# Two sequences per core: halves of the recurrent block beside halves of the feed-forwards, in one ordered chain between attentions

### Which function is being tuned?

```python
def rglru_mixer(x, w_in, conv_w, conv_b, gate_w, gate_b, a_param, w_out):   # width 1280, 10 blocks of 128
    y_br, x_br = jnp.split(x @ w_in, 2, axis=-1)
    y_br = jax.nn.gelu(y_br)
    xc = causal_dwconv(x_br, conv_w, conv_b)                                # 4 taps
    g = sigmoid(einsum('bsnc,gncd->gbsnd', blocks(xc), gate_w) + gate_b)
    log_a = -8.0 * g[0] * softplus(-a_param)
    a, mult = exp(log_a), sqrt(-expm1(2.0 * log_a))
    h = scan over time of h = a * h + mult * g[1] * xc
    return (h * y_br) @ w_out

def conv_ffn(x, w_in, conv_w, conv_b, w_out):                               # D_FF 3072
    a, b = jnp.split(x @ w_in, 2, axis=-1)
    a = causal_dwconv(a, conv_w, conv_b)                                    # 3 taps
    return (jax.nn.gelu(a) * b) @ w_out

def reference(x, ...):
    h = x
    h = h + rglru_mixer(rmsnorm(h), ...);  h = h + conv_ffn(rmsnorm(h), ...)
    h = h + nsa_mixer(rmsnorm(h), ...);    h = h + conv_ffn(rmsnorm(h), ...)
    return rmsnorm(h)
```

### What was edited?

The sequence of 2048 tokens is cut into two halves of 1024, and each half of the recurrent block or of a feed-forward is a unit. What lies between two attentions becomes one chain of such halves: a half of the recurrent block is put beside a half of a feed-forward, also that of the sequence before. For two sequences the chains are: recurrent half (0,0) alone, feed-forward 0 half 0 with recurrent half (0,1), feed-forward 0 half 1; attention; feed-forward 1 half 0, feed-forward 1 half 1 with recurrent half (1,0), feed-forward 0 half 0 with recurrent half (1,1), feed-forward 0 half 1; attention; feed-forward 1 in two halves and the final norm. Conv edges and the scan's state pass between halves in small tiles (fseam, lseam, carry). At build time a list scheduler lays the operations of a chain into one fixed order for each engine and picks the PSUM pair of each TensorE tile. Buffers change: both kinds of stage now have their own at the same time, l_r, l_ig, l_m and l_xcb are single instead of double, f_act and f_wo six instead of eight, f_act half as long; weights of a stage are fetched once for each half. The conv of the feed-forward reads PSUM, and its second evacuation (f_apad) is gone. The final norm writes in place into hT, and stores and the next loads go by halves of the sequence. The stage functions of before (lru_tensor, ffn_tensor and the like, with their fixed tile orders) are removed; what ScalarE and the rest of VectorE run for one tile is the same as before, with the waits renumbered.

```diff
-    K.xo = K.xn[:].rearrange("p k t -> p (k t)").bitcast(F32).rearrange("p (b k t) -> p b k t", b=2, k=KC)
...
+        K.l_win = [sb("l_win%d" % i, [128, KC, 256], BF16) for i in range(2)]
+        K.f_win = [sb("f_win%d" % i, [128, KC, 256], BF16) for i in range(2)]
+        K.f_wo = [sb("f_wo%d" % i, [128, D], BF16) for i in range(6)]
+        f_act = [sb("f_act%d" % i, [128, HT], BF16) for i in range(6)]
+        K.f_act = [t[:] for t in f_act]
+        K.f_ac = [sb("f_ac%d" % i, [128, HT]) for i in range(2)]
         K.l_gw = [sb("l_gw%d" % i, [128, 2, 128], BF16) for i in range(2)]
         K.l_wo = [sb("l_wo%d" % i, [128, D], BF16) for i in range(6)]
-        K.l_xcb = [sb("l_xcb%d" % i, [128, HT], BF16) for i in range(2)]
-        K.l_win = [sb("l_win%d" % i, [128, KC, 256], BF16) for i in range(2)]
-        hy = sb("l_hy", [128, 8, NT], BF16)
+        hy = sb("l_hy", [128, 8, HT], BF16)
         K.l_hy = [hy[:, i] for i in range(8)]
-        for_norms(hy[:, 2:4].rearrange("p b t -> p (b t)"), 0, 1)
-        K.l_y = [sb("l_y%d" % i, [128, HT]) for i in range(3)]
-        K.l_xc = [sb("l_xc%d" % i, [128, HT]) for i in range(4)]
-        K.l_r = [sb("l_r%d" % i, [128, HT]) for i in range(2)]
-        K.l_ig = [sb("l_ig%d" % i, [128, HT]) for i in range(2)]
-        K.l_m = [sb("l_m%d" % i, [128, HT]) for i in range(2)]
-    with contextlib.ExitStack() as ph:
-        sb = on(ph)
-        K.f_wo = [sb("f_wo%d" % i, [128, D], BF16) for i in range(8)]
-        K.f_win = [sb("f_win%d" % i, [128, KC, 256], BF16) for i in range(2)]
-        K.f_act = [sb("f_act%d" % i, [128, NT], BF16) for i in range(8)]
-        K.f_apad = [sb("f_apad%d" % i, [128, 2 + NT]) for i in range(2)]
-        K.f_ac = [sb("f_ac%d" % i, [128, HT]) for i in range(3)]
-        sb("f_gap", [128, 3600])
-        for_norms(sb("f_norm", [128, 4096], BF16)[:], 2, 4)
+        K.l_xc = [sb("l_xc%d" % i, [128, HT]) for i in range(2)]
+        K.l_xcb = sb("l_xcb", [128, HT], BF16)
+        K.l_yg = sb("l_yg", [128, HT])
+        K.l_r = sb("l_r", [128, HT])
+        K.l_ig = sb("l_ig", [128, HT])
+        K.l_m = sb("l_m", [128, HT])
+        K.carry = sb("carry", [128, LN])
+        K.lseam = sb("lseam", [128, LN, 3])
+        K.fseam = sb("fseam", [128, FJ, 2])
+        for_norms(sb("h_norm", [128, 3072], BF16)[:], 1, 0, 1, 2, 4)
...
+class Half:
+    def __init__(self, F, R, norms):
+        self.F, self.R, self.norms = F, R, norms
+        self.Z = 2 * (2 * F[0] + F[1]) + F[2] if F else None
+        self.N = 2 * R[0] + R[1] if R else None
+class Chain:
+    def __init__(self, halves):
+        self.halves = halves
+        self.order, self.pair = chain_order(halves)
+        self.norms = [key for h in halves for key in h.norms]
+def make_chains(nseq):
+    def first(s):
+        out = [(s - 1, 4, 2), (s - 1, 4, 3)] if s else []
+        return [Half((s, 0, 0), (s, 1), out + [(s, 0, 2), (s, 0, 3), (s, 1, 2), (s, 1, 3)]), Half((s, 0, 1), None, [(s, 2, 0), (s, 2, 1)])]
+    chains = [Chain([Half(None, (0, 0), [(0, 0, 0), (0, 0, 1), (0, 1, 0), (0, 1, 1)])] + first(0))]
+    for s in range(nseq):
+        after = [Half((s, 1, 0), None, [(s, 3, 2), (s, 3, 3)])]
+        if s + 1 < nseq:
+            after += [Half((s, 1, 1), (s + 1, 0), [(s, 4, 0), (s, 4, 1), (s + 1, 0, 0), (s + 1, 0, 1), (s + 1, 1, 0), (s + 1, 1, 1)])] + first(s + 1)
+        else:
+            after += [Half((s, 1, 1), None, [(s, 4, 0), (s, 4, 1)]), Half(None, None, [(s, 4, 2), (s, 4, 3)])]
+        chains.append(Chain(after))
+    return chains
...
+GROUP = [range(0, 4), range(4, 10)]
+WEIGHT = {
+    "a": ("PE", 346), "b": ("PE", 346), "o": ("PE", 174), "x": ("PE", 346), "y": ("PE", 346), "r": ("PE", 45), "i": ("PE", 45),
+    "lo": ("PE", 220), "ss": ("PE", 45),
+    "tap": ("ACT", 121), "gelu": ("ACT", 105), "ltap": ("ACT", 121), "cast": ("ACT", 105), "tr": ("ACT", 111), "ti": ("ACT", 111),
+    "gates": ("ACT", 490), "lgelu": ("ACT", 105), "sq": ("ACT", 105), "ln": ("ACT", 260),
+    "conv": ("DVE", 280), "times": ("DVE", 125), "res": ("DVE", 125), "lconv": ("DVE", 430), "intake": ("DVE", 125),
+    "scan": ("DVE", 370), "hy": ("DVE", 125), "lres": ("DVE", 125), "xn": ("DVE", 550),
+    "fin": ("POOL", 60), "fout": ("POOL", 60), "lin": ("POOL", 60), "lgate": ("POOL", 60), "lout": ("POOL", 60), "fetch": ("SP", 2000)}
+TABLE = {"gelu": "gg", "lgelu": "gg", "tr": "gg", "ti": "gg", "gates": "es", "ln": "ne"}
+HASTE = {"times": 100, "res": 150, "lres": 0, "conv": 100, "gelu": 100, "tap": 150, "tr": 50, "lconv": -100, "hy": 150, "lgelu": -100, "gates": -50,
+         "x": 50, "r": 150, "cast": -100, "xn": 50, "ti": 200, "intake": -50, "sq": -50}
...
+        if half.R:
+            old = max([q for q in range(h) if halves[q].R], default=None)
+            def was(kind, n, *more):
+                return (kind, h, n) + more if n >= 0 else (kind, old, n + LN) + more
+            for n in range(LN):
+                op(("lin", h, n), was("y", n - 2))
+                op(("lgate", h, n), was("i", n - 2))
+                op(("lout", h, n), ("lo", h, 0, 7) if n >= 6 else ("lo", old, 1, 7))
+                op(("x", h, n), ("lin", h, n), was("i", n - 2), *x_there)
+                op(("ltap", h, n), ("x", h, n), was("intake", n - 2))
+                op(("lconv", h, n), ("ltap", h, n))
+                op(("cast", h, n), ("lconv", h, n), was("i", n - 1))
+                op(("r", h, n), ("cast", h, n), ("lgate", h, n))
+                op(("i", h, n), ("r", h, n))
+                op(("y", h, n), ("i", h, n))
+                op(("tr", h, n), ("r", h, n), was("hy", n - 1))
+                op(("ti", h, n), ("i", h, n), ("tr", h, n))
+                op(("gates", h, n), ("ti", h, n))
+                op(("intake", h, n), ("ti", h, n))
+                op(("lgelu", h, n), ("y", h, n), was("hy", n - 1), ("gates", h, n))
+                op(("scan", h, n), ("gates", h, n), ("intake", h, n))
+                op(("hy", h, n), ("scan", h, n), ("lgelu", h, n), ("lo", h, 0, 7) if n >= 8 else ("lo", old, 1, 7))
+                for G in range(2):
+                    if n == GROUP[G][-1]:
+                        for i in range(8):
+                            op(("lo", h, G, i), ("hy", h, n), ("lout", h, n))
+                            op(("lres", h, G, i), ("lo", h, G, i))
+        for k, (s, gi, tt) in enumerate(half.norms):
+            if gi == 1:
+                norm(h, k, ("lres", h, 1, 4 * (tt % 2) + 3))
+        if half.F:
+            def prior(kind, j):
+                return (kind, h, j) if j >= 0 else (kind, last, j + FJ)
+            tokens = [("xn", q, halves[q].norms.index(key)) for q in range(h) for tt in (2 * half.F[2], 2 * half.F[2] + 1)
+                      for key in [(half.F[0], 1 + 2 * half.F[1], tt)] if key in halves[q].norms]
+            for j in range(FJ):
+                freed = ("o", h, (j - 6) // 4, 7) if j >= 6 else ("o", last, 5, 7)
+                op(("fin", h, j), prior("b", j - 2))
+                op(("fout", h, j), freed)
+                op(("a", h, j), ("fin", h, j), prior("b", j - 1), ("o", h, (j - 9) // 4, 7) if j >= 9 else None, *tokens)
+                op(("b", h, j), ("a", h, j), freed if j >= 1 else None)
+                op(("tap", h, j), ("a", h, j), prior("times", j - 2))
+                op(("conv", h, j), ("tap", h, j))
+                op(("gelu", h, j), ("conv", h, j))
+                op(("times", h, j), ("gelu", h, j), ("b", h, j), freed)
+                if j % 4 == 3:
+                    for i in range(8):
+                        op(("o", h, j // 4, i), ("times", h, j), ("fout", h, j))
+                        op(("res", h, j // 4, i), ("o", h, j // 4, i))
+            last = h
...
+def chain_order(halves):
+    need = chain_needs(halves)
+    place = {name: i for i, name in enumerate(need)}
+    order = {e: [] for e in ("PE", "ACT", "DVE", "POOL", "SP")}
+    free_at = {e: 0 for e in order}
+    users = {name: [] for name in need}
+    open_needs = {name: len(set(need[name])) for name in need}
+    for name in need:
+        for b in set(need[name]):
+            users[b].append(name)
+    ready = {name: 0 for name in need if not open_needs[name]}
+    pairs, held, pair_of, table, done = {p: 0 for p in range(4)}, {}, {}, "g", {}
+    while ready:
+        best = None
+        for name, at in ready.items():
+            engine = WEIGHT[name[0]][0]
+            start = max(at, free_at[engine])
+            if engine == "PE" and not (name[0] == "ss" and name[3] > 0):
+                if not pairs:
+                    continue
+                start = max(start, min(pairs.values()))
+            rank = (start - HASTE.get(name[0], 0), place[name])
+            if best is None or rank < best[0]:
+                best = rank, name, start
+        _, name, start = best
+        engine, weight = WEIGHT[name[0]]
+        if name[0] in TABLE:
+            weight += 0 if TABLE[name[0]][0] == table else 128
+            table = TABLE[name[0]][1]
```

(174 more changed lines are left out.)

717 lines of the change are left out of this document (240 added, 477 removed).

### Where does the old version spend its time?

The page is one execution under the profiler, slowest core; times in us unless marked ns, Lnnn a source line. Parts: engine busy times, 40 slices in busy tenths (PEclk is TensorE's granted clock), DMA queues, the critical chain, the costliest instruction groups (busy, mean ns, idle before and its releaser), DMA issues.

```text
span 4558.1 us, 68378 instructions; the slowest of 8 cores (4504.0 to 4558.1 us)
## 1 busy us (share of the span) xinstructions
PE 3947.8 (87%) x24832; PEld 1943.6 (43%) x25268; DVE 2603.6 (57%) x4058; ACT 2229.6 (49%) x2304; POOL 265.0 (6%) x484
## 2 busy tenths in 40 slices
PE   4787999988888889999767789998888888899997
PEld 1333444434555553444223334443455555444442
DVE  4876556545655445655658755656355554455545
ACT  4874332236677784223358643232366678642322
POOL 0000000110000000000000000001100000000000
PEclk9899999999999999999878999999999999999987
DMA  4211221322211212122421122122312211122212
GB/s 98 33 26 23 46 42 28 52 39 33 37 26 21 32 22 47 33 37 42 119 63 27 24 40 40 28 44 36 56 24 32 32 19 25 22 51 37 42 28 74
DMA packets 82453, 180.52 MB, mean 40 GB/s; under 512 B 11656, under 2 KB 16008, under 8 KB 81360
## 3 DMA queue, kind: packets, MB, share of 16 engines
q0 software_dynamic: 64480, 142.38, 19.1%
q1 hardware_dynamic: 17648, 33.75, 2.5%
HBM read 301.67 MB, written 16.78 MB: 70 GB/s over the span
## 4 chain that ended last, share of the span: by engine, by line
PE 70%; DVE 13%; issue 8%; ACT 7%; DMA 2%; DVEq 0%; ACTq 0%; another core or an unknown queue 0%; POOL 0%; SPq 0%; POOLq 0%
PE pp L728 27%; PE pp L738 14%; PE pp L1347 4%; PE pp L459 4%; PE pp L1370 3%; DVE xn L294 3%; PE pp L1345 3%; PE pp L934 2%; PE pp L476 2%; PE pp L1395 2%; PE pp L1393 1%; PE pp L1349 1%; ACT n_pT L1422 1%; DVE l_xc L547 1%; DVE n_QA L1548 1%
## 5 line engine op out<-in xcount | busy, mean ns | idle before, releaser
L728 PE MATMUL pp<-xn,f_win 128*128 128x512 bf16 x6017 | 1354.6, 385 | 35.9 <-DVE f_act L783 13.8
L1422 ACT ACTIVATE n_pT<-pp 128x1024 bf16<-128x1024 f32 x888 | 871.3, 1023 | 285.3 <-PE pp L1347 100.3
L728 PEld LDWEIGHTS pp<-xn,f_win 128*128 128x128 bf16 x6144 | 607.0, 99 | 780.1 <-issue 112.6
L807 DVE SCALAR_TENSOR_TENSOR f_ac<-f_apad,fvec,f_ac 128x1024 f32<-128x1024 f32 x384 | 493.2, 1284 | 654.7 <-ACT f_ac L763 631.8
L760 ACT ACTIVATE f_apad<-pp 128x1024 f32<-128x1024 f32 x192 | 196.5, 1024 | 1168.1 <-PE pp L728 1164.3
L738 PE MATMUL pp<-f_act,f_wo 128*128 128x512 bf16 x3013 | 696.1, 390 | 52.9 <-DVE hT L793 28.1
L793 DVE TENSOR_TENSOR hT<-hT,pp 128x1024 f32<-128x1024 f32 x384 | 465.9, 1220 | 175.8 <-PE pp L738 173.9
L738 PEld LDWEIGHTS pp<-f_act,f_wo 128*128 128x128 bf16 x3072 | 304.2, 100 | 437.4 <-issue 128.6
L459 PE MATMUL pp<-xn,l_win 128*128 128x512 bf16 x1254 | 307.2, 406 | 76.0 <-DVE xn L294 38.1
L1347 PE MATMUL pp<-n_QA,n_KA 128*128 128x512 bf16 (+3 forms) x1188 | 336.5, 351 | 32.8 <-ACT n_pT L1422 15.6
L1370 PEld LDWEIGHTS pp<-n_Vaug,n_pT 128*128 128x128 bf16 x6592 | 301.7, 99 | 137.7 <-issue 33.3
(11 more groups left out here) (174 smaller groups left out, 3844.0 us busy)
## 6 DMA issues: line engine op xcount, KB each, us to landing
f_win<-ffn_win POOLq DMA_DIRECT2D x96, 512.0 KB, 5.2
n_wch<-nsa_wch POOLq DMA_DIRECT2D x144, 256.0 KB, 3.8
f_wo<-ffn_wout POOLq DMA_DIRECT2D x96, 256.0 KB, 6.0
hT<-xT SPq DMA_DIRECT2D x8, 2048.0 KB, 27.8
outT<-xn SPq DMA_DIRECT2D x8, 2048.0 KB, 9.6
l_win<-lru_win POOLq DMA_DIRECT2D x20, 512.0 KB, 5.6
l_wo<-lru_wout POOLq DMA_DIRECT2D x20, 256.0 KB, 4.8
n_W<-nsa_w POOLq DMA_DIRECT2D x4, 1024.0 KB, 17.3
```

The lines of the kernel that those rows point to most:

```text
L728: mm = e.matmul(ps[:, tsl(t)], lhsT=K.f_win[a % 2][:, kc, col:col + 128], rhs=K.xn[:, kc, tsl(tt)], start=(kc == 0), stop=(kc == KC - 1))
L807: e.scalar_tensor_tensor(out=K.f_ac[k % 3][:], in0=K.f_apad[j % 2][:, c + u * HT:c + (u + 1) * HT], scalar=K.fvec[:, L, j, c:c + 1], in1=K ...
L1422: e.activation(out=K.pT[ch.n % 3][:], in_=K.pair[ch.n % 2], func=AF.Exp).then_inc(K.c_exp, 1)
```

### How long did it take before?

| | |
|---|---|
| time, median of 3 | 4748.89 us (4525.8 to 4857.17) |
| the profiled execution's own time | 4559.36 us |
| its span (slowest core; all cores 4504.0 to 4558.1) | 4558.1 us |
| PE busy | 3947.8 us (87%) |
| DVE busy | 2603.6 us (57%) |
| ACT busy | 2229.6 us (49%) |
| POOL busy | 265.0 us (6%) |
| chain that ended last | PE 70%, DVE 13%, issue 8%, ACT 7%, DMA 2% |

### What was predicted before the run?

It took TensorE to bound the feed-forwards and no engine to be full in the recurrent block; 4545 - 165 (second sequence) - 110 (first) - 10 (tail) + 45 (three mixed halves) = 4305 us, range 4200 to 4430.

### Did it help?

Run time went down by 3.0%.

The changed kernel takes 4384.77, 4388.87 and 4390.72 us; the kernel before takes 4521.12 and 4525.8 us. The ratio of these is 0.9701, 95% interval 0.9673 to 0.9729: 3.0% faster, about 135 us. (Each kernel here also has executions in which the cores of a die show a lower granted clock and a longer time, as the medians of 4637 and 4749 us of the kernel before do; they are left out of all times and ratios that are compared in this document.)

The account below looks back on a forecast made before the run.

Parts of the forecast that it names:

- 240 us were forecast: Whole kernel: gains of 165, 110 and 10 us less 45 us charged, from about 4545 to 4305 us.
- 165 us between the two attentions: Second sequence's recurrent stage: both halves hidden beside feed-forward tiles, 405 - 240 = 165 us gained.
- 15 for each of two paired halves: Mixed halves: 15 us charged for each of three, for in-order queues, single buffers and a conv holding its PSUM pair.
- both fit: Mixed half: DVE asked for 305 of about 380 us of PE, ACT some 230; both fit.
- 27 us wait for the output: Boundary between the sequences: a 27 us wait for the output transfer, counted in the old 405 us stage.
- The last stretch: The tail with the last norms: may give 10 us.
- The forecast route to a slower kernel: In-order queues make TensorE wait in mixed halves, pure halves starve, clock falls to 0.84: about 4650 us; slower 0.03.
- The 240 us for them: Second sequence's recurrent stage: 1095 matmuls worth about 240 us at the feed-forward's pace.
- the term for the first chain: First sequence: first half alone with load about 195 us, second half 120; 425 - 315 = 110 us gained.
- The first recurrent half: Start, alone: 32 us load of x, ten blocks of about 13 us, norms and output tiles; about 195 us.
- The old first stage: First sequence's recurrent stage in the kernel before: taken as 425 us from the profile.
- 120 + 15: First sequence's second recurrent half, paired: costs 120 us, plus 15 us charged for a mixed half.

### Why the gain was 3.0% where 240 us were forecast

**What was right.** The prediction said that the recurrent block's matmuls would run at the feed-forward's pace beside feed-forward tiles, and that this would bring 165 us between the two attentions, less 15 for each of two paired halves, 135 in all. The stretch went from 1471 to 1339 us (medians of eight cores), 132 us, and the recurrent block's input matmuls take 225 ns of busy time each there, against 247 in the old stage. VectorE is busy 918 of 1349 us and TensorE 1265 on the slowest core, so both fit, as forecast. The two paired halves add 257 us there to what the rest takes without pairs, where 240 + 30 were forecast. Not all of the 132 us are the pairs' work: some 40 are gained in a kernel without any pair, 35 of them in feed-forward 1 with the final norm and the change of sequence, whose 27 us wait for the output the forecast had put into what the pairs would hide. The last stretch was to give 10 us and gave 18, also without a pair in it; both attentions together took 8 us more, for which there was no term either. The forecast route to a slower kernel, a clock that falls and starved pure feed-forward halves, didn't come: the granted clock is 0.98 between the attentions.

The prediction set 409 ns for an input matmul against 219 in the feed-forward. The first is a mean from start to end, with overlap, and the second a time over a count; by the second measure the old stage has 247. Its 1095 matmuls are also not the input matmuls (629) but all of the stage. The 240 us for them and the sum don't rest on the 409.

**The step that failed** is the term for the first chain, from the start to the first attention: 110 us, less 15 for its paired half, where the first attention started 2 us later. Forecast for it were 840 us, and it took 936. Its terms were off as follows.

- The first recurrent half, which has nothing beside it, was put at 195 us with the load of x. It took 285 us to the first feed-forward matmul (median of eight cores), 90 us more, and this is the main error.
- The old first stage was taken as 425 us. The first feed-forward matmul stood at 398 us on that core, so the feed-forward behind it was 537 us and not the 510 that the sum implied: 27 us of the gain never existed.
- Against these, the paired half added only 121 us where 120 + 15 were charged, and the feed-forward took 530 us in halves, 7 less: 90 + 27 - 14 - 7 = 96.

Of the 90 us, 18 are the start, shown: fourteen weight transfers, issued in the first 11 us, share the DMA engines with x; held back until x was there, they brought the first attention forward from 936 to 918 us and the kernel to about 4367 us. The Trainium skill says the same in "DMA: Bandwidth & Descriptors", section "Issuing engines are not separate DMA queues": transfers started by different engines interleave on the same 16 DMA engines. The trace agrees: x landed after 50.1 us beside them, 31.1 without, though SyncE issues x and GpSimd the weights.

The rest of the 90 us is the half itself: 219 us from its first input matmul to the feed-forward. The price was taken as about 13 us for a block of 128 channels by 1024 tokens; the old stage does two such tiles in 24.1 us in its first rounds and in 25.5 on average, and the changed kernel's lone half needs about 16.5 us for one. The 163 us that the forecast left for the half without the load were also less than the 175 that half of the old stage takes.

The start of the sum was off as well, and by luck to the other side: it began at about 4545 us, a middle of two runs of before, where 4521 and 4526 were measured beside the changed kernel. The gain fell short by 105 us (135 for 240), but the forecast time, 4545 - 240 = 4305, is only about 83 us under the 4385 to 4391 measured.

**The main cause of the outcome.** On balance the kernel is faster because of the pairs. With every recurrent half run alone, and all the rest of the change in place, the kernel took 4641 us, 1.027 of the time before (1.024 to 1.029); with the three pairs it took 4388. Three pairs give 253 us. With only the first recurrent half of the second sequence run alone, the stretch between the attentions grew by 84 us. In that stretch TensorE was busy 1323 of 1512 us without pairs and 1265 of 1349 with them: about 104 us of idle time went, and 59 us because matmuls ran at a higher granted clock (0.94 without, 0.98 with).

The run without pairs also shows what ate much of this: cut into halves and run alone, the recurrent block costs 39 us more for a half (427 against 350 us for two). That this is so because the two tiles that used to fill each other's gaps now come one at a time is an argument, not shown. Between the attentions both halves are hidden and this cost is too; in the first chain one half stays in the open, and what its pair with the second half won (88 us: the first attention starts at 1024 us without it, at 936 with it) was paid back by two dearer halves (77 us) and the late x (20 us). Late in the first chain TensorE also waits 13.5 us for f_win, the feed-forward's input weights, and this is on the chain that ended last. That load was issued at 791 us, after the attention's first weights (two of them 1 MB each, from 779 us on), and took 21.4 us. Waits of TensorE from 800 to 900 us:

```profile
PE pp L601 <- DMA f_win<-ffn_win: 14.5, 2, 13.5
```

What its removal would give was not tested.

**Why a lone half is dear** is settled only in part. It is not the load of l_win, the block's input weights, although TensorE waits 40.2 us for it there: a block's two input products are x and y, and with y issued right behind x that wait is gone, and the first attention starts only 3.5 us earlier. The reader can see the next limit in ScalarE's order of that run. One of its quickest blocks (start us, us; the average is 15.6 us):

```profile
121.07 1.28 ACT L683 ACT_TABLE_LOAD   x1
122.36 1.24 ACT L683 ACTIVATE l_m<-l_r,lca 128x1024 f32<-128x1024 f32 x1
123.51 1.23 ACT L684 ACTIVATE l_r<-l_r,lca 128x1024 f32<-128x1024 f32 x1
124.75 1.28 ACT L686 ACT_TABLE_LOAD   x1
126.05 1.15 ACT L686 ACTIVATE l_m<-l_m,quarter 128x1024 f32<-128x1024 f32 x1
127.10 1.19 ACT L664 ACTIVATE l_xc<-pp,lvec 128x1024 f32<-128x1024 f32 x1
128.31 1.28 ACT L691 ACT_TABLE_LOAD   x1
129.60 1.02 ACT L691 ACTIVATE l_yg<-pp 128x1024 f32<-128x1024 f32 x1
130.52 1.05 ACT L668 ACTIVATE l_xcb<-l_xc 128x1024 bf16<-128x1024 f32 x1
132.51 1.11 ACT L676 ACTIVATE l_r<-pp,lgb 128x1024 f32<-128x1024 f32 x1 [0.95 <-DVE l_hy L785]
134.46 1.11 ACT L678 ACTIVATE l_ig<-pp,lgb 128x1024 f32<-128x1024 f32 x1 [0.83 <-PE pp L627]
135.59 1.28 ACT L683 ACT_TABLE_LOAD   x1
```

and the kernel before, two tiles in one round:

```profile
147.86 1.28 ACT L509 ACT_TABLE_LOAD   x1
149.16 1.24 ACT L509 ACTIVATE l_m<-l_r,lca 128x1024 f32<-128x1024 f32 x1
...
153.81 1.28 ACT L514 ACT_TABLE_LOAD   x1
155.11 2.19 ACT L514 ACTIVATE l_m<-l_m,quarter 128x1024 f32<-128x1024 f32 x2
157.20 1.99 ACT L520 ACTIVATE l_xcb<-l_xc 128x1024 bf16<-128x1024 f32 x2
159.21 1.28 ACT L526 ACT_TABLE_LOAD   x1
160.50 2.10 ACT L526 ACTIVATE l_y<-pp 128x1024 f32<-128x1024 f32 x2
```

From table load to table load this block takes 14.52 us, ScalarE idle for only 1.8 of them, and three loads of 1.28 us are paid for one tile, not for two. That reading is an argument from the trace and was not confirmed: with two blocks' gates under common loads and double buffers (15 loads for 30) the half became slower, its first feed-forward matmul at 310.5 against 285 us, since the fixed order then let ScalarE wait for TensorE. What a lone half would take in an order that keeps both full was not found.

**The wait for the next sequence's x** (17.3 and 18.3 us between the attentions) was on the chain and was still worth nothing by itself: with 44 us given to the scheduler for the store and the load, near the 43 measured, the scheduler removed it, and on the same core the stretch stayed at 1343 us, as TensorE waited for f_win and for normed tokens at the start of the feed-forward halves in its stead.

### What carries over to other kernels?

Price a pairing by what the paired piece costs alone in the new form, not by its share of the old stage: cut into halves and run alone, the recurrent block cost 213 us a half where it had cost 175, and one half left in the open ate the gain of one pair. Read stage borders from the first instruction of the next stage, on several cores. The longest wait in a stretch names who came last, not what its removal gives: 40 us of waits for weights were worth 3.5 us and 36 us of waits for x nothing, while a start delayed by prefetches, which no wait of the weights showed, was worth 18.

### What did the runs show of the hardware?

Weights fetched far ahead of their use are not free: 14 transfers of 256 or 512 KB in the first 11 us made the median time from issue to landing of x 50.1 us, where it was 31.1 with them held back (34.6 in the kernel before). Doubling the feed-forward's weight traffic, from a DMA share of 0.23 to 0.44 in that stage, did not slow it (537 us before, 530 in halves with nothing beside them, medians of eight cores), although one wait of 13.0 us for f_win stands in it.

A table load of ScalarE shows as 1.28 us, and the next ACTIVATE begins 1.29 to 1.30 us after the load does (121.07 to 122.36, 124.75 to 126.05). The Trainium skill, "ScalarE: Activation LUTs", section "What ACT_TABLE_LOAD costs", gives about 1283 ns for the load and about 1380 ns for a drain, 2.66 us for each switch. The load agrees; no time of a drain stands in these rows, and the measured 1.29 us decide.

A recurrent half alone leaves TensorE at a mean granted clock of 0.84 of full speed from 67 to 287 us, made up of stretches at 1.00 (2.4 GHz) and at 0.50 (1.2 GHz); TensorE is busy 149 of these 220 us. Beside a feed-forward half it is busy 203 of 214 us, and the clock is 1.00. The 320 input matmuls alone, in the two windows (us, PE busy, PEld busy, PEclk, DMA share, GB/s):

```profile
67.00:287.00 220.00, 94.19 (x320) 35.91 (x318) 0.84 0.25 42
2086.00:2300.00 214.00, 72.14 (x320) 30.65 (x319) 1.00 0.43 71
```

The same matmuls take 22 us less at the full clock: idle time costs a second time, in the matmuls behind it.
